# Identity-by-ones products added in TensorE's waits of a fused decoder layer

## The edit

A helper `spin(b, count)` issues `count` products of `ident` with `ones`, 128x128 float32, each written over the same columns of PSUM bank `b`; nobody reads them. It is called at eight places.

```diff
+            def spin(b, count):
+
+                for _ in range(count):
+                    pe.matmul(bank[:, b, 0:P], ident[:, :], ones[:, :], start=True, stop=True)
+
...
+            pe.wait_ge(ada1_done, KD - 2)
+            spin(3, 10)
             ada1_columns(0)
+            spin(3, 10)
...
             pe.matmul(bank[0:1, 7, 0:E], ones[0:1, 0:1], rb_row[:, :], start=False, stop=True).then_inc(shift_done, 1)
 
+            spin(5, 16)
             pe.wait_ge(res_done, 2 * NPROJ)
...
+            spin(6, 8)
             pe.wait_ge(mask_done, 1)
...
+            spin(6, 4)
             gather(0, [0, 1], (6, 7))
             pe.wait_ge(tok_copied, 1)
...
             turn_gate_up(last)
+            spin(0, 6)
             for step in range(4):
                 scatter(last - 1, step)
+                if step == 0:
+                    spin(0, 8)
                 if step == 3:
                     turn_choice(last)
                 down(last, step)
+            spin(0, 8)
             for step, banks in enumerate(LAST_BANKS):
                 scatter(last, step, banks)
```

## What the kernel has to compute

```python
mod = (silu(c) @ w_ada + b_ada)                    # sh1, sc1, g1, sh2, sc2, g2
h = x * (1.0 + sc1) + sh1                          # needs the first column sums
mix = hybrid_mixer(h, w_in, ...)                   # h @ w_in, two mixers, @ w_o
x = layer_norm(ALPHA * x + (1.0 + g1) * mix, ln1_g, ln1_b)
h = x * (1.0 + sc2) + sh2
logits = h @ router_w + router_b                   # 32 experts, top 4 per token
top_v, top_i = lax.top_k(logits, 4); top_w = softmax(top_v)
for e in range(32):
    g = minimum(h @ w_gate[e] + b_gate[e], 7.0); u = clip(h @ w_up[e] + b_up[e], -7.0, 7.0)
    act = g * sigmoid(1.702 * g) * (u + 1.0)
    out = out + combine[..., e:e+1] * (act @ w_down[e] + b_down[e])
x = layer_norm(ALPHA * x + (1.0 + g2) * out, ln2_g, ln2_b)
```

## Baseline

| | before |
|---|---|
| time, median of 3 runs | 1754.84 us (1752.44 to 1755.14) |
| profiled execution: its own time / its span | 1758.51 / 1756.8 us |
| busy share of the span | PE 94%, DVE 55%, ACT 29% |
| mean granted clock of TensorE (1.00 is 2.4 GHz) | 0.971 |
| chain that ended last | PE 84%, DMA 9%, DVE 4% |

### Its profile

The page is one execution under the profiler, slowest core; times in us unless marked ns, Lnnn a source line. Parts: engine busy times, 40 slices in busy tenths (PEclk is TensorE's granted clock), DMA queues, the critical chain, the costliest instruction groups (busy, mean ns, idle before and its releaser), DMA issues.

```text
span 1756.8 us, 22540 instructions
## 1 busy us (share of the span) xinstructions
PE 1644.9 (94%) x8135; PEld 949.4 (54%) x8135; DVE 959.3 (55%) x1317; ACT 503.4 (29%) x862; POOL 75.1 (4%) x141
## 2 busy tenths in 40 slices
PE   2799999999999999799999999999999999999983
PEld 1667887888877887533444344434443344334441
DVE  6886788875777887444343433343334333433337
ACT  2333344543553433311221112112221221122121
POOL 3110000100001100000000000000000000000000
PEclk8798999999999999899999999999999999999996
DMA  9996899997758897889999999999999999999962
GB/s 385 388 408 192 313 376 344 333 333 241 282 186 316 319 354 268 318 305 389 426 427 427 427 428 427 427 427 427 427 428 427 427 427 427 427 427 427 426 259 124
DMA packets 136243, 638.84 MB, mean 364 GB/s; under 512 B 12178, under 2 KB 13650, under 8 KB 76514
## 3 DMA queue, kind: packets, MB, share of 16 engines
q1 hardware_dynamic: 119360, 545.88, 77.4%
q0 software_dynamic: 15088, 89.46, 13.5%
q10 hardware_dynamic: 1746, 2.82, 0.4%
HBM read 635.99 MB, written 2.14 MB: 363 GB/s over the span
## 4 chain that ended last, share of the span: by engine, by line
PE 84%; DMA 9%; DVE 4%; issue 1%; ACT 1%; ACTq 0%; SPq 0%; DVEq 0%
PE bank L1073 24%; PE bank L1120 12%; PE bank L726 11%; PE bank L727 10%; PE bank L728 10%; PE bank L1050 7%; DMA late<-in_w_up 6%; PE bank L1107 4%; PE bank L677 2%; DMA ada<-in_w_ada 1%; DMA raw<-in_w_in 1%; DVE acc L1554 1%; PE bank L1062 1%; DMA raw<-in_w_o 1%; PE bank L711 1%
## 5 line engine op out<-in xcount | busy, mean ns | idle before, releaser
L2050 DVE SCALAR_TENSOR_TENSOR out_acc<-bank,comb,out_acc 128x512 f32<-128x512 f32 x264 | 185.9, 746 | 428.7 <-PE bank L1107 428.6
L727 PE MATMUL bank<-raw_lo,hT_hi 128*128 128x512 f32 x704 | 280.3, 398 | 0.0
L1120 PE MATMUL bank<-late,act 128*64 128x512 f32 x1056 | 251.7, 608 | 2.8 <-DVE act L2067 2.8
L1453 ACT ACTIVATE tok_ab<-bank,shift_col,gain_col 128x128 f32<-128x128 f32 (+1 forms) x288 | 106.5, 450 | 349.1 <-PE bank L1050 310.5
L1073 PE MATMUL bank<-raw,tok_b 128*64 128x512 f32 x816 | 186.3, 598 | 0.2
L1073 PE MATMUL bank<-raw,tok_ab 128*64 128x512 f32 x768 | 173.8, 594 | 0.0
L1597 DVE TENSOR_TENSOR raw_lo<-raw,w_hi_a 128x1024 fp32r<-128x1024 f32 x104 | 125.6, 1222 | 80.6 <-ACT w_hi_a L1196 80.6
L1196 ACT ACTIVATE w_hi_a<-raw 128x1024 fp32r<-128x1024 f32 x104 | 109.8, 1060 | 205.8 <-PE bank L728 133.5
L1196 ACT ACTIVATE w_hi_b<-raw 128x1024 fp32r<-128x1024 f32 x104 | 109.3, 1061 | 156.3 <-PE bank L728 129.8
L726 PE MATMUL bank<-w_hi_a,hT_hi 128*128 128x512 f32 x352 | 142.9, 406 | 9.6 <-issue 4.4
L727 PEld LDWEIGHTS bank<-raw_lo,hT_hi 128*128 128x128 f32 x704 | 134.3, 191 | 30.0
(11 more groups left out here) (308 smaller groups left out, 1782.0 us busy)
## 6 DMA issues: line engine op xcount, KB each, us to landing
late<-in_w_down SPq DMA_DIRECT2D x132, 1024.0 KB, 19.3
raw<-in_w_gate SPq DMA_DIRECT2D x99, 1024.0 KB, 17.9
raw<-in_w_up SPq DMA_DIRECT2D x99, 1024.0 KB, 20.0
raw<-in_w_in SPq DMA_DIRECT2D x72, 1024.0 KB, 7.2
raw<-in_w_ada POOLq DMA_DIRECT2D x40, 1024.0 KB, 7.0
late<-in_w_gate SPq DMA_DIRECT2D x33, 1024.0 KB, 17.8
late<-in_w_up SPq DMA_DIRECT2D x33, 1024.0 KB, 19.8
ada_b<-in_w_ada POOLq DMA_DIRECT2D x18, 1024.0 KB, 5.6
```

The source lines that it names most:

```text
L727: pe.matmul(o, a_hi, lo, start=False, stop=False)
L1120: last = pe.matmul(bank[half * SLOTS:(half + 1) * SLOTS, 2 + n // 2, :], act[:, c, :], ring[GU + c][:, n, :], start=(c == 0), stop=(c == F ...
L1453: last = act_.activation(dst(k), src[:, :, c, :], ACT.Identity, scale=gain_col[:, k:k + 1], bias=shift_col[:, k:k + 1])
L2050: dve.scalar_tensor_tensor(out=o, in0=bank[:, banks[half], :], scalar=comb[:, tb, bass.ds(X, 1)], in1=o, op0=ALU.mult, op1=ALU.add).then_i ...
```

## Measured

The edit hardly moved the run time (-0.28%).

| | before | after |
|---|---|---|
| median of 16 runs each | 1756.68 us (1752.44 to 1759.33) | 1752.2 us (1747.92 to 1754.33) |
| ratio, 95% interval | | 0.9972 (0.9965 to 0.9979) |
| span of the profiled execution | 1756.8 us | 1751.1 us |
| mean granted clock in it | 0.971 | 0.979 |

The ratio is 4.9 us off 1756.68, with an interval of 3.7 to 6.1 us. The change made the kernel faster, by less than the 7.5 us forecast. The forecast of 1747.3 us was also counted from 1754.84 us, the median of the first three runs of the kernel before; the median of all 16 is 1.8 us higher.

A forecast was written before the change was run, and what follows sets the result against it. It took TensorE, on the chain at half clock after each wait, as the bound where the change acts: 4.2 + 2.3 + 1.0 = 7.5 us off 1754.8 gives 1747.3 us, range 1743 to 1752.5.

The forecast's parts named there:

- The added products fit in the waits at full clock: All filled waits: each added product takes about 0.25 us; sixteen make 4.0 us in a wait of 5.23.
- Router: 4.2 us: Router to first gather: turning products save about 1.9 us, the gather 2.0, the mask's small products about 0.3.
- The loads of the experts start earlier by as much: Experts: loads wait for TensorE's releases until about 810 us, so the saturated stream behind starts 4.2 us earlier.
- End: 2.3 us: Last down and scatters: first eight down products go from 3.68 to 1.94 us, neighbouring scatters give about 0.6.
- First column sums: 1 us: Column sums and first `w_in` products shorten by about 5 us, but full DMA engines to 125 us leave 1 us.
- short dip of the transfers: Behind the first column sums: earlier releases may fill one dip in the transfers, counted as 1 us.
- The way to slower: All groups: clock stays down, added products take 0.43 us each, ending at about 1760 us; slower by over 0.2%: chance 0.05.
- six overruns listed: Groups of ten, eight and four at low clock overrun their waits by 1.4, 0.8, 0.6, 0.6, 1.1 and 1.2 us.

## Afterwards

### Why the prediction was right in direction and too large in size

The cause of the measured gain: the added products keep TensorE busy while it waits, so the work behind the wait runs at the granted clock of 1.00 (2.4 GHz) and not at 0.50 (1.2 GHz). The first eight products of the last down, for one, take 1.94 us and not 3.68. Two places pay. With only the router's three groups kept the kernel was 3.0 us faster (1.6 to 4.6), with only the last task's three 2.8 us (1.4 to 4.4), with only the two around the first column sums 0.0 us (within 1.6). All together gave 4.9 us (3.7 to 6.1).

- *The added products fit in the waits at full clock, at 0.25 us each.* Right at the router and at the end: sixteen took 3.84 us, 0.24 each, and idle time of 0.18 to 1.46 us was left in every wait. Wrong ahead of the first `w_in` product: ten took 4.31 to 4.62 us in three executions, longer than the wait of 2.87 us. The Trainium skill, "TensorE: Matmul & The Clock Gate", "What's actually happening", says that "the default state is throttled, and activity releases the throttle"; the traces agree at the router, with 0.60 from 712 to 719 us before and 1.00 after.
- *Router: 4.2 us, from turning products at 6.44 us and a gather at 5.96.* This term was mis-sized, by 0.8 us. The mechanism was right, and against the very execution that the rows came from the stretch did shorten by 4.4 us. But those rows were one draw. From the router's bias product to task 1 of the experts, four executions with these waits unfilled took 47.65, 47.01, 46.23 and 45.71 us (mean 46.65), and the prediction rested on the longest. Three with the waits filled took 43.25, 43.24 and 43.23 us. So the gain is 3.4 us in the mean, and the timed 3.0 us agrees. The waits themselves have the same length each time (5.23, 2.65 and 1.15 us); what varies is how much of the work behind them the clock is down. The Trainium skill, "TensorE: Matmul & The Clock Gate", "What's actually happening", also says that one kernel shows different numbers of slow products from run to run, counted at its start; the four unfilled executions agree for waits in mid-kernel, with the turning products at 5.08 to 6.44 us.
- *The loads of the experts start earlier by as much, so the gain reaches the end.* Right within the spread: from task 1 to the last turn it is 956.6 us before and 956.4 us with the router's groups alone (956.2 to 957.8 over eight executions), and that kernel's time fell. In the changed kernel's profile this stretch is the longest of the eight, so the 5.7 us between the two profiled spans are 0.1 us ahead of the router, 4.4 at it, 1.2 lost behind it and 2.4 at the end.
- *End: 2.3 us.* Right. From the last turn to the span's end five executions without these products took 46.0 to 46.1 us and three with them 43.7 to 43.8.
- *First column sums: 1 us, as the DMA engines are full until 125 us.* No gain was timed, but 0.0 us within 1.6 does not tell nothing from 1 us. The DMA share was 1.03 from 54 to 61 us and 1.03 to 1.04 from 100 to 125 us, with and without the products. The short dip of the transfers that was to give the 1 us (0.85 from 70 to 76 us before) was filled in two of three executions with them (1.05 and 1.03, in the third 0.82). In addition the clock did not rise reliably: from 54 to 61 us it was at 0.62 and 0.66 in two of them, where the first `w_in` product started 0.8 and 1.0 us sooner, and at 0.50 in the third, where it started 1.4 us late. No lead is left further on: the router's bias product starts at 706.2 to 708.4 us in five executions without them and at 706.4 to 707.9 us in three with them.
- *The way to slower: the clock stays down and the groups overrun their waits.* It came true only at the first column sums, where no cost was timed; a product there took 0.42 to 0.46 us (0.43 was counted). Of the six overruns listed, 1.4, 0.8, 0.6, 0.6 and 1.1 us follow from the waits. The 1.2 us does not: six products at 0.43 us would overrun the wait of 1.73 us by 0.85.

With the corrected router term and nothing for the first column sums the sum is 3.4 + 2.3 + 0 = 5.7 us, inside the measured 3.7 to 6.1 us. What is left between 5.7 and 4.9 us isn't resolved. The time of 1752.2 us lies only 0.3 us inside the stated range; of its 4.9 us above the forecast of 1747.3, 1.8 are the base of 1754.8 us, which three runs had given, and not the change.

One further wait looks like a loss at first: in the profile after the change the 3.4 us wait for DVE's norm, at 760 us, is followed by bias and down products that take 1.4 us longer than before. But the stretch from these bias products to the next gate and up products is long (9.0 us) in a second profile of the unchanged kernel too, and the first profile's 7.40 us stands alone among seven executions with this wait unfilled (the others took 8.85 to 9.04). So the change did not cause it. Filling this wait too gave a ratio of 0.9958 (0.9946 to 0.9971) beside the change's 0.9972 (0.9965 to 0.9979). In its profile the stretch takes 7.42 us, but nothing of that is seen by the last turn (957.0 us from task 1, within the range above), so it stays open whether that gains.

### What to carry to other kernels

Filling a wait of TensorE with idle work paid here where TensorE's next products lay on the path to the end and the fill was shorter than the wait: 2.3 us at the end and about 3.4 us at the router. Where full DMA engines set the pace no gain was resolved, and there the fill outlasted the wait. Take the price of a lowered clock from several executions (one trace gave 4.4 us for what was 2.5 to 4.4 us), and read a second profile of the unchanged kernel before calling a difference a cost of the change.

### What the runs showed of the hardware

A wait of 2.65 us was enough for the clock to be down behind it. With only the longer wait ahead of the turning products filled, the granted clock was 1.00 from 712 to 719 us and 0.73 from 719 to 730; the first mask product behind the 2.65 us took 0.63 us instead of 0.41, and the gather, behind 1.15 us more of waiting, 5.65 us instead of 3.84. More surprising, with the norm's wait filled up to 0.54 us of idle time the clock still fell to 0.57 from 766 to 770 us, behind bias products with 32 rows; no run here tells why. And filling a wait in which the clock stands at 0.50 is no sure thing: with ten added products ahead of them, the 32 column-sum products took 6.99 us in one execution, where they take 6.96 us without, and 5.16 and 4.72 us in two others. In the first of these TensorE was busy from 49.0 to 64 us but for 0.3 us, with the added products and the one-column sums, and the granted clock read 0.50 all the while.
